# Layer 1's modulation computed ahead of the first mixture of experts

### Which function is being tuned?

```python
for l in range(2):
    mod = silu(cond) @ w_ada[l] + b_ada[l]          # 1024 -> 6 * 1024
    sh1, sc1, g1, sh2, sc2, g2 = split(mod, 6)
    h = rms_norm(x, norm1_g[l]) * (1 + sc1) + sh1
    out = attention_and_gating(h) @ w_out if l == 0 else pool_mixer(h) * pool_scale
    x = x + g1 * out
    h = rms_norm(x, norm2_g[l]) * (1 + sc2) + sh2
    x = x + g2 * moe(h)     # 16 experts: w_gate, w_up 1024x512, w_down 512x1024, f32
```

### Which lines change?

Batches 3, 4 and 5 move ahead of the first mixture. Batch 1 is done in one piece before the attention's last transposes; half of batch 2 moves from the residual to the end of attention; batch 3 stands around norm 2's second transposes; batch 4 in three pieces in routing, with the zeroing of the accumulators moved behind it in layer 0; batch 5 between the overflow tile's matmuls, one step behind each of its eight. The splits of batches 3 and 4 go into the tile on VectorE, ahead of batch 5, and that of batch 5 behind. The copies on ScalarE follow. The ring's plan puts layer 1's twelve units ahead of layer 0's experts, which now start in slot 6, with only the pool weights left between the mixtures; layer 0's first nine expert units wait for the modulation units in their slots.

```diff
+ADA_BANK = (6, 7, 6, 0, 7, 7)
...
-    second = [("ada", 12 + i, (7 + i) % NSLOT) for i in range(8)] + [("pool", 0, 6)]
-    second += [("ada", 20 + i, (7 + i) % NSLOT) for i in range(4)]
+    first += [("ada", 12 + i, i_slot) for i, i_slot in enumerate((4, 5, 6, 1, 3, 7, 8, 0, 2, 1, 4, 5))]
+    second = [("pool", 0, 0)]
     units, layers = {}, []
-    for plan, start in ((first, 4), (second, 2)):
+    for plan, start in ((first, 6), (second, 1)):
         for kind, u, slot in plan:
...
                     wait_used(before)
+                elif i == 4:
+                    eng.wait_ge(att_ready, 2)
+                    eng.wait_ge(o_psum, 2)
+                    eng.wait_ge(state_out, 32)
                 if kind == "pool":
...
                         wait_used(last_unit[i])
-                    elif l == 0 and i == 4:
-                        eng.wait_ge(att_ready, 2)
-                        eng.wait_ge(o_psum, 2)
-                        eng.wait_ge(state_out, 32)
+                    elif l:
+                        wait_expert_unit(0, NPAIR * PAIR_UNITS - NSLOT + len(second_units) + n)
...
 
-                if b >= 2:
-                    eng.wait_ge(mod_ready, b - 1)
+                if 0 in chunks and b in (2, 5):
+                    eng.wait_ge(mod_ready, (1, 5)[b == 5])
                 for k in chunks:
                     i, fill, _ = UNIT["ada", 4 * b + k // 2]
                     if k % 2 == 0:
                         eng.wait_ge(w_landed[i], 16 * fill)
                     w = slot(i).rearrange("p (k g n) -> p k g n", k=2, g=4)[:, k % 2, :, :]
                     for g in range(4):
-                        mm(bank[6 + b % 2][32 * g:32 * g + 32, :], condT[:, k, :], w[:, g, :],
+                        mm(bank[ADA_BANK[b]][32 * g:32 * g + 32, :], condT[:, k, :], w[:, g, :],
                            start=k == 0, stop=False, skip_group_check=True)
 
             def ada_bias(b):
                 for g in range(4):
                     a = 4 * b + g
-                    last = mm(bank[6 + b % 2][32 * g:32 * g + 2 * NPART, :],
+                    last = mm(bank[ADA_BANK[b]][32 * g:32 * g + 2 * NPART, :],
                               ident[0:32, a:a + 1].broadcast_to([32, 2 * NPART]), bada[:, :],
                               start=False, stop=True, skip_group_check=True)
                 last.then_inc(ada_done, 1)
-
-            def ada_batch(b):
-                ada_products(b)
-                ada_bias(b)
 
             def broadcast_mod(out, l, j, hf, s):
                 u = mod_unit(j, hf)
                 g = u % 4
                 eng.wait_ge(mod_ready, 3 * l + u // 4 + 1)
                 return mm(out, sel_b[32 * g:32 * g + 32, s * P:(s + 1) * P],
-                          modp[32 * g:32 * g + 32, u // 4 % 3, :], start=True, stop=True)
+                          modp[32 * g:32 * g + 32, (3 * l + u // 4) % 4, :], start=True, stop=True)
 
             def norm_scales(n, s):
 
...
                     last = mm(bank[7][32 * g:32 * g + 32, 0:NS * P], rwp[:, k, :], hT[:, k, :],
                               start=k < 4, stop=k >= 4, skip_group_check=True)
                 last.then_inc(lgT_psum, 1)
+                if l == 0:
+                    ada_bias(3)
                 eng.wait_ge(lgT_sb, l + 1)
                 for s in range(NS):
                     last = mm(bank[6][:, s * NE:(s + 1) * NE], lgT[:, s * P:(s + 1) * P], col(C_CMP, NE),
                               start=True, stop=True)
                 last.then_inc(logit_psum, 1)
-                for b in range(4):
-                    mm(bank[b][:, :], zero_b[:, 0:P], zero_b[:, :], start=True, stop=False, skip_group_check=True)
+                if l == 0:
+                    ada_products(4, range(5))
+                else:
+                    zero_accumulators()
 
                 eng.wait_ge(rank_ready, 1)
                 eng.wait_ge(chosen, l + 1)
...
                 mm(bank[6][:, 96:112], ones_b, m0, start=True, stop=False)
                 mm(bank[6][:, 96:112], ones_b, m1, start=False, stop=True).then_inc(pos_psum, 1)
+                if l == 0:
+                    ada_products(4, range(5, 7))
                 for part, pairs in enumerate((range(1), range(1, NPAIR))):
                     eng.wait_ge(S_ready, 2 * l + part + 1)
                     for p in pairs:
                         for s in range(NS):
-                            last = mm(bank[5 + 2 * part][:, 8 * p:8 * p + 8], S[:, s, P * p:P * p + P],
+                            last = mm(bank[5 - part][:, 8 * p:8 * p + 8], S[:, s, P * p:P * p + P],
                                       pick[:, s, 2 * p:2 * p + 2, :].rearrange("t e c -> t (e c)"),
                                       start=s == 0, stop=s == NS - 1)
                     last.then_inc(slots_psum, 1)
+                    if l == 0 and part == 0:
+                        ada_products(4, range(7, KD))
+                        ada_bias(4)
 
             def gathered_transposes(p):
                 eng.wait_ge(xs_in[p % 2], 16 * (p // 2 + 1))
...
                                       start=k == 0, stop=k == KD - 1, skip_group_check=True)
                         last.then_inc(ovf_pe, 1)
+                        if first and l == 0:
+                            ada_products(5, range(k, k + 1))
+                    if first and l == 0:
+                        ada_bias(5)
+                        zero_accumulators()
                     eng.wait_ge(ovf_dve, dve + 4)
...
                     scatter(n, 0)
                     scatter(n, 1).then_inc(scat_done, 1)
 
+            def alone(l):
+                if l == 0:
+                    ada_products(5)
+                    ada_bias(5)
+                    zero_accumulators()
+
             def moe(l):
                 eng.wait_ge(counted, l + 1)
-                overflow(eng, ovf_pe, OVF_PE, l, overflow_tile(l))
+                overflow(eng, ovf_pe, OVF_PE, l, overflow_tile(l), alone)
                 eng.wait_ge(routed, l + 1)
+                eng.wait_ge(mod_ready, 2 * NPART)
                 gathered_transposes(NPAIR * l)
                 for p in range(NPAIR):
                     pair(l, p)
...
                 score(3 + 2 * hp, 1, 1, (2 * hp, 2 * hp + 1)).then_inc(score_psum, 1)
-            ada_products(1, range(4))
+            ada_products(1)
             eng.wait_ge(a_map, 4)
             for hh in range(H):
                 last = nc.tensor.transpose(bank[0][:, hh * P:(hh + 1) * P], prob[0][:, 0, hh, :], ident)
             last.then_inc(aT_psum, 1)
+            ada_bias(1)
             for hp in range(2):
                 eng.wait_ge(a_map, 6 + 2 * hp)
...
                 last = mm(o, aTs[:, hh, 1, :], vv[:, 1, hh * P:(hh + 1) * P], start=False, stop=True)
             last.then_inc(o_psum, 1)
-            ada_products(1, range(4, KD))
-            ada_bias(1)
+            ada_products(2, range(4))
             eng.wait_ge(att_ready, 2)
...
                     eng.wait_ge(gate_sb, ri - 1)
                 broadcast_mod(bank[4 + ri % 2][:, :], 0, G1, u, s).then_inc(res_ready, 1)
                 if ri == 2:
-                    ada_batch(2)
+                    ada_products(2, range(4, KD))
+                    ada_bias(2)
             norm_scales(1, 1)
             eng.wait_ge(res_used, 4)
             norm_shifts(1, 1)
-            transpose_rows(2)
+            transpose_rows(2, (0,))
+            ada_products(3, range(6))
+            transpose_rows(2, (1,))
+            ada_products(3, range(6, KD))
             route(0)
             moe(0)
             residual_gates(1, 0, G2)
-
-            ada_batch(3)
             eng.wait_ge(res_used, 8)
             norm_modulation(2)
 
...
-                evac(modp[:, b % 3, :], bank[6 + b % 2]).then_inc(mod_first, 1)
+                evac(modp[:, b % 4, :], bank[ADA_BANK[b]]).then_inc(mod_first, 1)
 
             def squares(n, s):
 
...
                     load(e, KD + OVF_BUFS)
+                    if first:
+                        alone(l)
 
                 return tile
...
             def split(b):
 
                 eng.wait_ge(mod_first, b + 1)
-                v, part = bank[6 + b % 2][:, :], modp[:, b % 3, :]
+                v, part = bank[ADA_BANK[b]][:, :], modp[:, b % 4, :]
                 chain(eng.scalar_tensor_tensor(rest, part, col(C_PART, 1), v, ALU.mult, ALU.add))
...
             def overflow_tile(l):
-                def tile(u, e, q):
+                def tile(u, e, q, first=False):
                     pe = tile_count(OVF_PE, l, u, q)
                     shape = [P, NS, 2, CAP]
...
                     eng.tensor_copy(xs[0][:, 0:512], bank[6][:, :]).then_inc(ovf_dve, 1)
                     eng.wait_ge(ovf_pe, pe + 2)
                     eng.tensor_copy(hTf[:, 0:512], bank[4][:, :]).then_inc(ovf_dve, 1)
+                    if first and l == 0:
+                        split(3)
+                        split(4)
```

(39 more changed lines are left out.)

### What did one profiled run look like?

One profiled execution on the slowest core, in us unless ns is written; L12 is line 12 of the kernel. 1 busy time (PEld: TensorE's weight loads), 2 busy tenths in 40 slices (PEclk: granted clock), 3 DMA queues, 4 the chain that ended last, 5 costly groups with the idle time before them and its releaser, 6 DMA issues.

```text
span 834.9 us, 7223 instructions
## 1 busy us (share of the span) xinstructions
PE 672.8 (81%) x2950; PEld 273.9 (33%) x2953; DVE 191.4 (23%) x502; ACT 102.8 (12%) x203; POOL 18.9 (2%) x26
## 2 busy tenths in 40 slices
PE   3499996994354999999799896953399999978995
PEld 0144453432111343333233333411134333333331
DVE  0548026236400110110010017276001101000002
ACT  0110124201010100010000012121110000101001
POOL 0000000000000000000000000000100000000000
PEclk9689998995676999999999997975599999999998
DMA  8899360999463599999999999999679999999981
GB/s 344 329 365 364 117 213 10 426 400 422 177 202 104 225 427 427 425 427 426 428 427 429 425 420 419 412 431 426 244 288 427 430 426 425 425 429 427 427 345 50
DMA packets 39246, 292.00 MB, mean 350 GB/s; under 512 B 4484, under 2 KB 6276, under 8 KB 20772
## 3 DMA queue, kind: packets, MB, share of 16 engines
q1 hardware_dynamic: 32132, 272.03, 78.7%
q0 software_dynamic: 3040, 11.01, 3.5%
q10 hardware_dynamic: 4032, 8.39, 3.1%
HBM read 287.75 MB, written 3.67 MB: 349 GB/s over the span
## 4 chain that ended last, share of the span: by engine, by line
PE 38%; DMA 23%; DVE 3%; SPq 2%; issue 1%; PEldq 1%; ACT 1%; PEld 0%; ACTq 0%; DVEq 0%; POOLq 0%
PE bank L583 28%; DMA ring<-in_w_up_dram 15%; PE bank L603 5%; DMA ring<-in_w_gate_dram 4%; DMA ring<-in_w_ada_dram 3%; SPq L312 2%; PE bank L576 2%; PE bank L478 1%; DMA work<-h_rows,slot_row 1%; PEldq L428 1%; ACT work L858 1%; PE bank L598 1%; DVE h L1082 0%; DVE work L1094 0%; DVE x L1100 0%
## 5 line engine op out<-in xcount | busy, mean ns | idle before, releaser
L583 PE MATMUL bank<-ring,work 128*64 128x512 f32 x1536 | 345.6, 607 | 26.1 <-DMA ring<-in_w_up_dram 18.2
L583 PEld LDWEIGHTS bank<-ring,work 128*64 128x64 f32 x1536 | 119.1, 140 | 248.6 <-issue 246.2
L726 PE MATMUL bank<-ring,hT 128*128 128x512 f32 x160 | 71.2, 607 | 0.8 <-ACT hT L888 0.8
L1245 DVE TENSOR_TENSOR work<-work,bank 128x512 f32<-128x512 f32 x16 | 11.0, 688 | 241.4 <-PE bank L583 241.4
L478 PE MATMUL bank<-ring,condT 128*32 128x512 f32 x384 | 49.8, 666 | 18.2 <-DMA ring<-in_w_ada_dram 18.2
L603 PE MATMUL bank<-hT,work 128*128 128x512 f32 x128 | 60.2, 596 | 1.8 <-DVE hT L1249 1.8
L858 ACT ACTIVATE work<-bank 128x512 f32<-128x512 f32 x51 | 30.0, 597 | 236.0 <-PE bank L576 137.6
L1249 DVE COPY hT<-bank 128x512 f32<-128x512 f32 x16 | 11.1, 692 | 159.3 <-PE bank L583 159.3
L726 PEld LDWEIGHTS bank<-ring,hT 128*128 128x128 f32 x160 | 31.0, 195 | 39.9 <-issue 39.9
L576 PE MATMUL bank<-tab,work 128*128 128x128 f32 x64 | 10.8, 322 | 23.8 <-DMA work<-h_rows,slot_row 23.8
L603 PEld LDWEIGHTS bank<-hT,work 128*128 128x128 f32 x128 | 22.1, 192 | 21.4 <-issue 21.4
(11 more groups left out here) (208 smaller groups left out, 398.1 us busy)
## 6 DMA issues: line engine op xcount, KB each, us to landing
ring<-in_w_gate_dram SPq DMA_DIRECT2D x32, 2048.0 KB, 28.7
ring<-in_w_up_dram SPq DMA_DIRECT2D x32, 2048.0 KB, 29.9
ring<-in_w_down_dram SPq DMA_DIRECT2D x32, 2048.0 KB, 30.2
ring<-in_w_ada_dram SPq DMA_DIRECT2D x24, 2048.0 KB, 21.5
ring<-in_w_in_dram SPq DMA_DIRECT2D x5, 2048.0 KB, 20.7
ring<-in_w_out_dram SPq DMA_DIRECT2D x2, 2048.0 KB, 10.2
h_rows<-h POOLq DMA_DIRECT2D x4, 512.0 KB, 11.6
gam<-in_norm_g_dram ACTq DMA_DIRECT2D x3, 512.0 KB, 4.0
```

The costliest lines, as they stand in the source:

```text
L583: last = mm(out[CAP * q:CAP * (q + 1), :], lhs[:, k, CAP * q:CAP * (q + 1)], w(k), start=k == 0, stop=k == nk - 1, skip_group_check=True)
L726: last = mm(bank[i % 2][:, :], hT[:, k, s * P:(s + 1) * P], w[:, k, :], start=k == 0, stop=k == KD - 1)
```

### What were the times without the change?

| what | before |
|---|---|
| time, median of 3 runs (lowest to highest) | 836.13 us (835.39 to 836.24) |
| the profiled execution: its time, its span | 836.65 us, 834.9 us |
| TensorE busy, VectorE busy, ScalarE busy | 672.8, 191.4, 102.8 us |
| DMA, mean over the span | 292.00 MB, 350 GB/s |
| first mixture: first gather's transposes start; gates of the residual behind it start | 269.41, 497.13 us |
| second mixture: first gather's transposes start | 597.63 us |
| DMA rate from 209 to 227, 227 to 242, 242 to 272 us | 202, 216, 105 GB/s |
| DMA rate from 272 to 499, 598 to 835 us | 409, 363 GB/s |
| TensorE's granted clock from 187 to 209 us | 0.56 |

### What happened to the run time?

Change in run time: +1.5%.

| what | before | after |
|---|---|---|
| time, median (lowest to highest) | 835.76 us (833.69 to 836.24, 4 runs) | 848.53 us (848.03 to 851.39, 4 runs) |
| ratio after to before, 95% interval | | 1.0148 [1.012, 1.0176] |
| the profiled execution: its time, its span | 836.65, 834.9 us | 848.03, 846.2 us |
| overflow tile's first matmul starts | 221.38 us | 216.93 us |
| first mixture: first gather's transposes start | 269.41 us | 301.13 us |

The change is slower by 12.8 us; the spans differ by 11.3 us. The span splits into four stretches. To the first mixture's transposes it loses 31.7 us (269.41 to 301.13). The first mixture takes 227.3 us instead of 227.7. Between the mixtures, from the residual's gates to the second mixture's transposes, 81.6 us stand where 100.5 stood, a gain of 18.9. The rest takes 236.3 instead of 237.3. So 31.7 - 0.5 - 18.9 - 1.0 = 11.3 us.

A forecast was written before the change was run, and what follows sets the result against it. The prediction took both mixtures to be bound by the ring's transfers. It summed -15.2 us between the mixtures and +13 ahead of the first to -2.2 from 836.1, so 834 us, leaning to 832; range 820 to 845.

The forecast's parts named there:

- +5 us on that: Overflow tile ahead of the first mixture: its loads meet ring transfers that were blocked there before, estimated at +5 us.
- +3 us on the gather behind: Gather behind the overflow tile's loads, ahead of the first mixture: estimated to cost +3 us.
- the strongest way to the other side: Overflow tile: small packets get a poor share beside the ring's, 10 us more lost, 843 us; chance of slower overall 0.37.
- +4 us on this: Overflow tile: it waits for two splits ahead of batch 5, costing +4 us.
- -3.5 in the residual: Residual ahead of the first mixture: half of batch 2 leaves, half of 7.07 us, so -3.5 us.
- +4.5 in layer 0's second norm, routing and attention: Ahead of the first mixture: batch 3 costs +2.5 us in norm 2's hole and +1 after; routing and attention +1.
- 2.8 us at the scales of layer 1's first norm: Between the mixtures: the batch hiding residual and root leaves, so scales follow the root's end and 2.8 us go.
- about 8 at the pool products: Between the mixtures: the middle batch, 7.71 us and a bias of 1.04, leaves ahead of the pool products; about 8 us go.
- 15.2 in all: Between the mixtures: total gain from the three batches leaving, 15.2 us.
- 4.4 at the scales of layer 1's second norm: Between the mixtures: the batch ahead of norm 3 leaves, 552.13 to 556.53, so 4.4 us go.

### Why was the prediction wrong?

**The main cause.** The change made the kernel 12.8 us slower (848.53 against 835.76), because layer 0's first nine expert units (loads of 2 MB of expert weights) lost their place in the ring's queue, the one queue that fills the nine weight slots in a fixed order. Before, they were issued by 188 us, and from 216 to 249 us this queue moved nothing, while the overflow tile (extra work ahead of the mixture for an expert with more than 64 tokens) fetched its weights by ScalarE's queue in pieces of 256 KB. With layer 1's twelve modulation units ahead of them, the expert units were issued from 199.8 us on, and moved beside the tile's pieces. Between 212 and 245 us the ring then moved 11.63 MB and the pieces 2.17 MB, and a piece landed after 13 to 31 us instead of 3 to 5. With the expert transfers held until the first gather had landed, the stretch from the tile's first matmul to the mixture took 53.2 us instead of 84.2, so they cost 31.0 us. This held the first release of a slot, and with it the whole first mixture, from 281.1 to 314.1 us. Ahead of the first mixture 31.7 us were lost in all; the 18.9 us gained between the mixtures did not make up for them.

**The mechanism was named, its size was not.** The prediction had the tile's loads meet the ring's transfers, and put +5 us on that and +3 us on the gather behind, estimates that no row gave: 8 us where 31.0 were measured, 29.3 up to the tile's last product and 1.7 from there to the gather's transposes. The +5 us for the tile's loads is the step that failed, and with it a forecast of a few us less met +12.8 us. The prediction had 843 us as the strongest way to the other side, for small packets beside large ones with 10 us more in the tile, and even that was too little. What should have been reckoned is the share: rows of 2 KB beside contiguous rows of 16 KB. From 217 to 242 us, while pieces were on their way, the pieces' queue and the ring's passed 709 and 712 packets, so one for one, of 1.8 and 13.1 KB on average (1.29 MB / 709, 9.31 MB / 712). An estimate from the row sizes and the rate of both queues: 2 of every 18 KB at 418 GB/s are 46 GB/s, and the 1.57 MB of the tile's first six pieces take 34 us. In the trace the first was issued at 211.76 us and the sixth had landed at 244.78, 33.0 us later. With the ring's units in rows of 2 KB the kernel took 839.31 us, 9 us less, and the waits for pieces fell from 27.4 to 8.8 us.

The Trainium skill, "DMA: Bandwidth & Descriptors", section "Queues, rings and completion order", says that each DMA engine goes round the queues that have work for it, a packet at a time. The packet counts of the trace agree, 709 against 712 from 217 to 242 us. With the ring's rows of 2 KB they agree while pieces were on their way, 548 against 544 from 217 to 226 us and 608 against 606 from 238 to 244 us; over the whole stretch from 212 to 245 us they are 2012 against 3192, as the pieces came in bursts.

**TensorE's part was small.** The tile on TensorE waits until VectorE has split two batches of the modulation into bf16 parts, and the prediction put +4 us on this. The wait was 0.33 us: VectorE did both splits from 222.96 to 226.97 us, while TensorE waited for the first pieces and used them. With the expert transfers held until the gather had landed, the pieces came in time and the same wait was 2.86 us: some 3 of the 4 us were there, and the late pieces hid them. The 64 matmuls of layer 1's last batch, between the tile's own matmuls, were not in the sum. With the expert transfers held, all that the change adds from the tile's first matmul to the mixture cost 5.2 us on balance. With the 64 matmuls left out and nothing held, a single run took 849.02 us: where pieces are late, matmuls between the steps are hidden in the waits, and taking them away gains nothing.

**Ahead of the tile the change gained.** The prediction had the steps before the tile cost 1 us on balance (-3.5 in the residual, +4.5 in layer 0's second norm, routing and attention); they gained 4.45 us (the tile's first matmul starts at 216.93 us instead of 221.38). The gain is there at that norm's first transposes, which start at 185.40 us instead of 190.03; 3.4 us of it is the half batch that left the residual (3.64 us of matmuls instead of 7.07), as predicted. From them to the tile the two batches that were put in cost 0.2 us where 4.5 had been expected for all but the residual: most of their matmuls run where TensorE had stood idle. TensorE's granted clock is part of this. In the kernel before it was 0.50, the lower of its two levels (1.2 GHz), from 190 to 197 us, where TensorE was busy for 2.09 of 7 us. With a batch's matmuls in that hole TensorE was busy for all 7 us, the granted clock was 1.00, the upper level (2.4 GHz), and the transposes behind them took 1.16 us instead of 1.97.

**Between the mixtures it was right in size.** For the stretch in which three batches left, the prediction had 2.8 us at the scales of layer 1's first norm, about 8 at the pool products and 4.4 at the scales of layer 1's second norm, 15.2 in all. Counted from the residual's gates, the first norm's scales start after 10.62 us instead of 13.42 (2.8), the pool products gained 8.75 more (34.45 to 22.90), and the second norm's scales another 4.26 (59.40 to 43.59). A further 3.1 us came up to the transposes, 3.0 of them in the wait for the gather (12.63 to 9.65), which was not in the sum.

**Why holding the ring gave only part back.** With the transfers held until the tile's end the tile's waits vanished, but TensorE then waited 27.3 us for the gather, and the time was 843.73 us; held until the gather had landed, the mixture began at 271.96 us with an empty ring, and the time was 852.9. In each of the three places tried, beside the tile, beside the gather and behind both, the units cost time. Whether a part of the modulation could go ahead without pushing them back was not tried.

### What carries over to other kernels?

A queue that stands still may be what lets another transfer be quick: before idle DMA time is filled, look for the small transfers on the chain that run in it, and price them at the share that their packet size leaves them, not at their time alone. When work is moved ahead in a queue with a fixed order, follow what it pushes back and where that lands. Here a wait that was removed at one small transfer came back at the next one, as the same bulk was still to pass.

### What did the runs show of the hardware?

- A queue of small rows got a share by packets, not by bytes: 709 packets against 712 from 217 to 242 us, and 16% of the bytes (2.17 of 13.81 MB) beside the ring at 418 GB/s from 212 to 245 us.
- A gather of 128 rows of 4 KB landed 14.3 us after its issue beside the ring, against 5.0 without it. In the same two runs 12.9 and 5.6 us passed from the tile's last product to the gather's issue, behind TensorE's branches.
- Rows of 2 KB instead of 16 KB cost the two queues together little: 396 GB/s against 418. The ring alone moved 9.39 MB instead of 11.63 in 33 us, and the pieces 3.66 instead of 2.17.
